# A two-layer decoder trunk on one core: the order of the router's query chunks and the first expert picks, and the table of ring slots

## The chip, the cores and the metric

The kernel is one program on one core of a Trainium2 chip. The metric is the device time of an execution in microseconds (us). The engines are named as the profile names them: PE (TensorE, matmuls), DVE (VectorE), ACT (ScalarE), POOL (GpSimd, which here issues the gathers) and SP (SyncE, which issues the weight loads).

## The reference, cut to what matters

Two layers over 256 tokens of 1024 features, in float32. Each layer has a token-mixing half (adaLN-modulated RMSNorm, a combined input projection, sliding-window and stick-breaking attention, gated merge, output projection) and a PEER half, on which the change bears:

```python
h2 = rms_norm(x, norm2_g[l]) * (1.0 + scale2) + shift2
x = x + gate2 * peer_ffn(h2, peer_wq[l], peer_subkeys[l], peer_u[l], peer_v[l])

def peer_ffn(h, w_q, sub_keys, u, v):
    q = (h @ w_q).reshape(B, S, PEER_HEADS, 2, PEER_HALF)           # 8 heads, 2 halves of 128
    sk = jnp.einsum('bshpd,hpnd->bshpn', q, sub_keys)               # 128 sub-keys each
    top_s, top_i = lax.top_k(sk, PEER_TOPK)                         # 16 of each half
    cand_s = top_s[..., 0, :, None] + top_s[..., 1, None, :]        # 256 candidates
    best_s, best_pos = lax.top_k(cand_s, PEER_TOPK)                 # 16 experts per head and token
    gates = jax.nn.softmax(best_s, axis=-1)
    ...
    act = gelu(einsum('tkd,td->tk', take(u, idx), h))               # 128 experts per token
    return einsum('tk,tkd->td', gates * act, take(v, idx))
```

A token thus needs 128 rows of u and 128 rows of v per layer, which it alone chooses.

## The kernel before

Features lie on the 128 partitions for the dense part. The weights of each layer come as a stream of 128-column chunks of 512 KB, loaded by SP: 50 that are split in a high and a low part, then 16 query chunks (N_WQ) of the router, used as they are. A pair of query chunks gives one head.

The PEER half goes by tokens: partition = token. There are two halves of 128 tokens and 8 heads, so 16 units (UNITS); unit u is head u % 8 of token half u // 8, and has 16 picks. Pick n (0 to 255) is one expert for each of 128 tokens. For each pick:

- POOL gathers its 128 rows (u and v of an expert stand side by side, 2048 floats) by an indirect DMA into one of 14 slots (gather(n), L1567; here called fetch n). Which slot is SLOT_OF[n].
- DVE multiplies the u half with h2 and sums (pick_dots, L1367), four picks to a group (GROUP_OF; the last 16 picks in smaller groups).
- ACT applies GELU to the four results (pick_gelu, L989), DVE multiplies them with the softmax gates (pick_weights, L1382), ACT makes a diagonal matrix of each (pick_diag, L998).
- PE adds diagonal times the v half into PSUM (add_pick, L785), and signals slot_done: the slot is free for the next fetch that SLOT_OF gives it.

POOL issues the fetches in the order 0 to 255, each behind its own wait, so a fetch that waits holds those behind it. What a fetch waits for depends on its slot: on the pick that used the slot before; on the first use of slots 8 to 13 (tile late) on the end of the dense part; of slots 0, 1, 6 and 7 on the query chunks whose weights are parked in those bytes (PARK_AT): chunks 4 and 5 in slot 0, 6 and 7 in slot 1, 8 and 9 in slot 6, 10 and 11 in slot 7; of slots 4 and 5, which hold h2 by features (B_H), on h2tok_done, the second transposition of h2 (h2_by_tokens(1), L764). It writes into the PSUM tile acc, so it comes behind the last query chunk. Each unit also needs its indices (index_done).

The router's work: PE multiplies a query chunk (query_chunk, L727), ACT evacuates it (query_store, L913); when a pair is there, PE multiplies with the sub-keys (head_subkeys, L775), ACT evacuates the scores (store_subkeys, L976). DVE takes the top 16 of a unit in four parts (topk_part: two sub-key parts, pair sums, record with indices), LOOK units ahead of the picks. ACT makes the softmax exponential of a unit (pick_exp, L982, with a table load before and after), and DVE divides by its sum (unit_gates, L1374) ahead of the unit's first dots.

Each engine runs its own list, written out by hand. In the kernel before, PE does query chunks 0 to 7 first and the other eight behind groups of picks (WQ_BEHIND, HEAD_BEHIND); the second transposition follows group 10, that is pick 43. The slot table opens with a ring of ten slots (OPENING), then eleven and twelve, and has all fourteen from fetch 56.

Of the kernel before, what the change touches and what calls it, by code (L numbers as in the profile page):

```python
# [71 lines left out]
AHEAD_WQ = 8  # L72
WQ_BEHIND = {0: 8, 1: 9, 3: 10, 4: 11, 6: 12, 7: 13, 9: 14, 10: 15}
HEAD_BEHIND = {0: 3, 2: 4, 5: 5, 8: 6}
LAST_WQ = 10
LOOK = 2
# [19 lines left out]
EVACS = E_SK  # L96
# [9 lines left out]
RING = 14  # L106
LATE = 6
RING_BIG = RING - LATE
OPENING = [8, 9, 10, 11, 12, 13, 2, 3, 0, 1, 8, 9, 10, 11, 12, 13, 2, 3, 6,
           0, 1, 8, 9, 10, 11, 12, 13, 2, 3, 6, 0, 7]  # L110
TWELVE = [1, 8, 9, 10, 11, 12, 13, 2, 3, 6, 0, 7]
CYCLE = [4, 5] + TWELVE
SLOT_OF = (OPENING + TWELVE * 2 + [r for n, r in sorted(
    (RING * t + CYCLE.index(r) - (2 * min(t, 4) if r == 8 else 0), r)
    for r in range(RING) for t in range(SLOTS // RING))])[:SLOTS]
# [106 lines left out]
def build(nc, depth, consts, stream, ada, ada_pairs, subkeys, params, xT, cB, pos, final_g, pairs, outT):  # L222
    with ExitStack() as ctx:
# [346 lines left out]
        def _(pe):  # L570
# [221 lines left out]
            for L in range(depth):  # L792
# [47 lines left out]
                for c in range(2, AHEAD_WQ):  # L840
                    query_chunk(L, c)
                    if c == 2:
                        head_subkeys(L, 0)
                    elif c == 3:
                        head_subkeys(L, 1)
                    elif c == 6:
                        head_subkeys(L, 2)
                    if c == H2TOK_WQ:
                        h2_by_tokens(0)
                for g, (lo, hi) in enumerate(GROUP_OF):  # L850
                    for n in range(lo, hi):
                        add_pick(L, n)
                        if n == EARLY:
                            turn(L, 0, B_YT0)
                        if n == EARLY + 24:
                            ssq_half(L, 0)
                    if g in HEAD_BEHIND:
                        head_subkeys(L, HEAD_BEHIND[g])
                    if g in WQ_BEHIND:
                        query_chunk(L, WQ_BEHIND[g])  # L860
                    if g == LAST_WQ:
                        head_subkeys(L, 7)
                        pe.wait_ge(acc_free, nth(L, EVACS, EVACS + 2))
                        h2_by_tokens(1)
# [5 lines left out]
        def _(act):  # L870
# [134 lines left out]
            for L in range(depth):  # L1005
# [77 lines left out]
                for c in range(2, AHEAD_WQ - 1):  # L1083
# [5 lines left out]
                    elif c == 6:  # L1089
                        store_subkeys(L, 2)  # L1090
                    if c == EXP_WQ:
                        pick_exp(L, 0)
                for g in range(GROUPS):
                    pick_gelu(L, g)
                    pick_diag(L, g)
                    if g == 0:
                        query_store(L, AHEAD_WQ - 1)
                    elif g - 1 in WQ_BEHIND and g - 1 != LAST_WQ:
                        query_store(L, WQ_BEHIND[g - 1])
                    if g - 1 in HEAD_BEHIND:  # L1100
                        store_subkeys(L, HEAD_BEHIND[g - 1])
                    if g == LAST_WQ:
                        query_store(L, N_WQ - 1)
                        store_subkeys(L, 7)
# [33 lines left out]
        def _(dve):  # L1138
# [272 lines left out]
            for L in range(depth):  # L1411
# [65 lines left out]
                for u in range(2):  # L1477
                    scores_in(L, u)
                    for part in range(4 if u == 0 else 3):
                        topk_part(L, u, part)  # L1480
                dve.wait_ge(ada_free, nth(L, N_ADA, N_ADA2))
# [3 lines left out]
                for u in range(UNITS):  # L1485
                    unit_gates(L, u)
                    for q, g in enumerate(g for g in range(GROUPS) if GROUP_OF[g][0] // PICKS == u):
                        pick_dots(L, g)
                        if u == 0:
                            pick_weights(L, g)  # L1490
                        if g == 0:
                            topk_part(L, 1, 3)
# [4 lines left out]
                        if u:  # L1497
# [152 lines left out]
```

## Time and profile before

| | before |
|---|---|
| time, median of 3 runs | 1767.21 us (1766.72 to 1767.52) |
| profiled execution | 1767.52 us, its span 1765.7 us |
| PE busy | 1481.7 us (84%) |
| DVE busy | 1288.1 us (73%) |
| ACT busy | 545.4 us (31%) |
| POOL busy | 507.1 us (29%) |
| HBM read | 661.01 MB, 375 GB/s over the span |
| indirect DMAs | 282 into big, 230 into late |

The span is from the first to the last instruction of the profiled execution; the execution's own time is 1.8 us longer. Matmuls are pipelined, so a busy PE is not PE at its peak. A chain of waits is followed back from the last instruction. In the rows below, a timeline row has the start, the time, engine, line, operation, tiles, and in brackets the idle time ahead of it with what ended it. A float32 matmul is recorded as two instructions. Layer 0's PEER half runs from about 220 to 895 us of the span, layer 1's from about 1083 to the end.

### The profile page before, as it was taken

What the parts mean: (1) busy time and instruction counts of PE and PEld (TensorE: products, weight loads), DVE (VectorE), ACT (ScalarE), POOL (GpSimd) and SP (SyncE); (2) the same over time, 40 slices, a digit from 0 to 9 for tenths busy, and PEclk for the clock granted to TensorE, in tenths of its full rate; (3) what the DMA queues carried; (4) which work ended last, traced back from release to release, by engine and by line L of the source; (5) the groups of instructions that cost most, each with busy time, mean ns of one, the idle gap of its engine ahead of it and who ended that gap; (6) DMA issues with size and microseconds to landing.
All of it is one profiled execution on the core that took longest, in us unless ns stands there. A gap on an engine that the chain in (4) does not pass through costs nothing.

```text
span 1765.7 us, 17211 instructions
## 1 busy us (share of the span) xinstructions
PE 1481.7 (84%) x5752; PEld 879.6 (50%) x5752; DVE 1288.1 (73%) x2991; ACT 545.4 (31%) x1255; POOL 507.1 (29%) x556
## 2 busy tenths in 40 slices
PE   2999999987777878778889999999877777777787
PEld 2999976543333333233378998655333333333333
DVE  7898877667677676676579885876766766777755
ACT  3565432222222223222246663322222222222222
POOL 0000023342433334333200000343433334333330
PEclk8999999998999999998999999999999989989999
DMA  9777799999999999999957765999999999999995
GB/s 387 269 270 253 271 413 421 421 421 421 421 421 422 421 421 421 421 421 421 421 218 269 249 213 204 421 421 421 421 421 421 421 422 421 421 421 422 422 421 213
DMA packets 102616, 663.19 MB, mean 376 GB/s; under 512 B 11776, under 2 KB 11904, under 8 KB 31488
## 3 DMA queue, kind: packets, MB, share of 16 engines
q0 software_dynamic: 79488, 578.85, 79.7%
q1 hardware_dynamic: 23040, 83.26, 13.4%
q8 instruction: 45, 0.74, 0.2%
q14 instruction: 43, 0.35, 0.0%
HBM read 661.01 MB, written 1.05 MB: 375 GB/s over the span
## 4 chain that ended last, share of the span: by engine, by line
DMA 45%; PE 40%; DVE 11%; issue 2%; ACT 2%; SPq 1%; POOL 0%; DVEq 0%; ACTq 0%
DMA big<-pairs,big 32%; PE yac L785 16%; DMA late<-pairs,big 12%; PE acc L481 7%; PE pg L481 5%; PE acc L727 4%; DVE big L1367 2%; PE acc L651 1%; DVE big L1184 1%; DVE big L1250 1%; DVE wsp L460 1%; ACT big L998 1%; DVE big L1249 1%; DMA big<-ada 1%; PE yac L720 1%
## 5 line engine op out<-in xcount | busy, mean ns | idle before, releaser
L785 PE MATMUL yac<-big 128*128 128x512 f32 x1128 | 544.3, 631 | 100.1 <-ACT big L998 100.0
L785 PE MATMUL yac<-late,big 128*128 128x512 f32 x920 | 446.5, 632 | 123.4 <-ACT big L998 114.2
L785 PEld LDWEIGHTS yac<-big 128*128 128x128 f32 x1128 | 223.6, 202 | 402.4 <-issue 264.1
L1567 POOL DMA_INDIRECT big<-pairs,big x282 | 267.6, 949 | 405.9 <-PE yac L785 345.4
L785 PEld LDWEIGHTS yac<-late,big 128*128 128x128 f32 x920 | 178.4, 200 | 375.2 <-issue 213.0
L1567 POOL DMA_INDIRECT late<-pairs,big x230 | 217.9, 947 | 449.7 <-PE yac L785 357.4
L1367 DVE CUSTOM_DVE_ANT_0 big<-big,acc 128x1024 f32<-128x1024 f32 x148 | 179.5, 1220 | 116.0 <-DMA big<-pairs,big 115.7
L989 ACT ACTIVATE big<-big 128x4 f32<-128x4 f32 (+1 forms) x138 | 28.3, 205 | 684.1 <-DVE big L1367 684.0
L998 ACT ACTIVATE big<-con,big 128x128 f32<-128x128 f32 x512 | 164.7, 390 | 232.9 <-DVE big L1382 227.7
L1367 DVE CUSTOM_DVE_ANT_0 big<-big,pg 128x1024 f32<-128x1024 f32 x134 | 162.0, 1219 | 83.6 <-DMA big<-pairs,big 82.8
L1367 DVE CUSTOM_DVE_ANT_0 late<-late,pg 128x1024 f32<-128x1024 f32 x122 | 147.4, 1219 | 71.6 <-DMA late<-pairs,big 71.1
L1367 DVE CUSTOM_DVE_ANT_0 late<-late,acc 128x1024 f32<-128x1024 f32 x108 | 131.0, 1220 | 72.4 <-DMA late<-pairs,big 72.0
L481 PE MATMUL acc<-hs,wsp 128*128 128x256 f32 x1344 | 171.5, 285 | 0.0
L481 PEld LDWEIGHTS acc<-hs,wsp 128*128 128x128 f32 x1344 | 163.6, 191 | 4.8 <-issue 4.0
L453 ACT ACTIVATE wsp<-raw 128x1024 fp32r<-128x1024 f32 x100 | 104.9, 1056 | 94.3 <-PE acc L481 58.6
L460 DVE TENSOR_TENSOR wsp<-raw,wsp 128x1024 fp32r<-128x1024 f32 x100 | 121.8, 1221 | 16.7 <-ACT wsp L453 16.1
L1184 DVE CUSTOM_DVE_ANT_0 big<-big 128x1024 f32<-128x1024 f32 x96 | 116.4, 1220 | 13.9 <-DMA big<-ada_pairs 9.1
L1541 POOL DMA_DIRECT2D big<-ada_pairs x40 | 21.4, 536 | 364.4 <-DVE big L1184 331.9
L481 PE MATMUL pg<-hs,wsp 128*128 128x256 f32 x768 | 96.4, 285 | 5.8 <-DVE hs L1178 5.8
L481 PEld LDWEIGHTS pg<-hs,wsp 128*128 128x128 f32 x768 | 93.6, 191 | 7.1 <-issue 6.5
L1249 DVE MAX8 big<-big 128x8 f32<-128x128 f32 (+1 forms) x192 | 64.9, 338 | 18.0 <-ACT big L922 7.7
L727 PE MATMUL acc<-big 128*128 128x256 f32 x288 | 64.5, 379 | 0.0
(151 smaller groups left out, 1183.9 us busy)
## 6 DMA issues: line engine op xcount, KB each, us to landing
raw<-stream SPq DMA_DIRECT2D x114, 512.0 KB
big<-ada_pairs POOLq DMA_DIRECT2D x40, 1024.0 KB, 7.7
big<-stream SPq DMA_DIRECT2D x18, 512.0 KB, 8.0
big<-ada SPq DMA_DIRECT2D x16, 512.0 KB, 13.6
big<-pairs,big POOLq DMA_INDIRECT x282, 21.8
late<-pairs,big POOLq DMA_INDIRECT x230
big<-subkeys SPq DMA_DIRECT2D x2, 1024.0 KB, 13.3
x<-xT SPq DMA_DIRECT2D x1, 1024.0 KB, 10.3
```

What stands on the lines that cost most here:

```text
L453: nc.scalar.activation(split(L, m, 0, 0, CH), chunk_raw(L, m), ACT.Copy).then_inc(hi_done, 1)
L460: nc.vector.tensor_tensor(split(L, m, 1, 0, CH), chunk_raw(L, m), split(L, m, 0, 0, CH).bitcast(F32), ALU.subtract).then_inc(split_done, 1)
L481: mm = pe.matmul(out, split(L, m, a, k * P, (k + 1) * P), hs[:, b, k * T:(k + 1) * T], start=(k == k0 and n == 0), stop=(k == k1 - 1 and n ...
L727: mm = pe.matmul(out, chunk_raw(L, M_WQ + c)[:, k * P:(k + 1) * P], col(B_H + k * T + t0, t1 - t0), start=(k == 0), stop=(k == KD - 1))
L785: mm = pe.matmul(yac[:, 2 * t + w, :], diag(n), row(L, n)[:, D + w * 512:D + (w + 1) * 512], start=(n % (SLOTS // TT) == 0), stop=(n % (SL ...
L989: nc_act.activation(col(Q_ACT + n, end - n), col(Q_DOT + n, end - n), ACT.Gelu).then_inc(gelu_done, 1)
L998: nc_act.activation(diag(n), ident, ACT.Copy, scale=col(Q_ACT + n)).then_inc(diag_done, 1)
L1184: return v.tensor_tensor_reduce(w, w, cact, 1.0, 0.0, ALU.mult, ALU.add, out)
L1249: d.link(v.max(best, values))
L1367: ins = v.tensor_tensor_reduce(row(L, n)[:, 0:D], row(L, n)[:, 0:D], h2, 1.0, 0.0, ALU.mult, ALU.add, col(Q_DOT + n))
L1541: pool.dma_start(adab(a % SA, AP * CH), ada_pairs[n // AP, :, :]).then_inc(ada_in[a // AP % AB], 16)
L1567: g.indirect_dma_start(row(L, n), None, pairs, bass.IndirectOffsetOnAxis(ap=col(Q_IDX + n).bitcast(U32), axis=0)).then_inc(row_in[SLOT_OF[ ...
```

## The change

The lists of PE, ACT and DVE and the slot table are changed. PE now does all sixteen query chunks ahead of pick 16, with picks 0 to 3, 4 to 7, 8 to 11 and 12 to 15 behind chunks 7, 9, 11 and 13; head 7 and the second transposition follow chunk 15. ACT follows the same order. DVE finishes unit 1 ahead of the first dots, does the parts of unit 2 between the first groups, and stays three units ahead (LOOK) where it stayed two. The slot table opens with twelve slots (FIRST), and has all fourteen from fetch 26.

```diff
--- before.py
+++ after.py
@@ -69,11 +69,9 @@
 ADA_UNIT = 13
 H2TOK_WQ = 3
 EXP_WQ = 4
-AHEAD_WQ = 8
-WQ_BEHIND = {0: 8, 1: 9, 3: 10, 4: 11, 6: 12, 7: 13, 9: 14, 10: 15}
-HEAD_BEHIND = {0: 3, 2: 4, 5: 5, 8: 6}
-LAST_WQ = 10
-LOOK = 2
+GELU_WQ = (6, 8, 10, 12)
+PICKS_WQ = (7, 9, 11, 13)
+LOOK = 3
 SA = 4
 AP = 2
 AB = SA // AP
@@ -106,13 +104,11 @@
 RING = 14
 LATE = 6
 RING_BIG = RING - LATE
-OPENING = [8, 9, 10, 11, 12, 13, 2, 3, 0, 1, 8, 9, 10, 11, 12, 13, 2, 3, 6,
-           0, 1, 8, 9, 10, 11, 12, 13, 2, 3, 6, 0, 7]
-TWELVE = [1, 8, 9, 10, 11, 12, 13, 2, 3, 6, 0, 7]
-CYCLE = [4, 5] + TWELVE
-SLOT_OF = (OPENING + TWELVE * 2 + [r for n, r in sorted(
-    (RING * t + CYCLE.index(r) - (2 * min(t, 4) if r == 8 else 0), r)
-    for r in range(RING) for t in range(SLOTS // RING))])[:SLOTS]
+FIRST = [8, 9, 10, 11, 12, 13, 2, 3, 0, 1, 6, 7]
+CYCLE = FIRST[:2] + [4, 5] + FIRST[2:]
+BRIDGE = CYCLE[:12] + FIRST[:2] + CYCLE[12:]
+LAST_CYCLE = BRIDGE[2:]
+SLOT_OF = (FIRST * 2 + CYCLE * 8 + BRIDGE + LAST_CYCLE * 8)[:SLOTS]
 USES = [[n for n in range(SLOTS) if SLOT_OF[n] == r] for r in range(RING)]
 DIAGS = 8
 GROUP = 4
@@ -837,31 +833,29 @@
                 ssq(nth(L, 2, 2), N_OUT - 2, KD)
 
                 query_first(L)
-                for c in range(2, AHEAD_WQ):
+                for c in range(2, N_WQ):
                     query_chunk(L, c)
                     if c == 2:
                         head_subkeys(L, 0)
                     elif c == 3:
                         head_subkeys(L, 1)
-                    elif c == 6:
-                        head_subkeys(L, 2)
+                    elif c >= 6 and c % 2 == 0:
+                        head_subkeys(L, c // 2 - 1)
                     if c == H2TOK_WQ:
                         h2_by_tokens(0)
-                for g, (lo, hi) in enumerate(GROUP_OF):
-                    for n in range(lo, hi):
-                        add_pick(L, n)
-                        if n == EARLY:
-                            turn(L, 0, B_YT0)
-                        if n == EARLY + 24:
-                            ssq_half(L, 0)
-                    if g in HEAD_BEHIND:
-                        head_subkeys(L, HEAD_BEHIND[g])
-                    if g in WQ_BEHIND:
-                        query_chunk(L, WQ_BEHIND[g])
-                    if g == LAST_WQ:
-                        head_subkeys(L, 7)
-                        pe.wait_ge(acc_free, nth(L, EVACS, EVACS + 2))
-                        h2_by_tokens(1)
+                    for g, step in enumerate(PICKS_WQ):
+                        if step == c:
+                            for n in range(*GROUP_OF[g]):
+                                add_pick(L, n)
+                head_subkeys(L, 7)
+                pe.wait_ge(acc_free, nth(L, EVACS, EVACS + 2))
+                h2_by_tokens(1)
+                for n in range(GROUP_OF[len(PICKS_WQ)][0], SLOTS):
+                    add_pick(L, n)
+                    if n == EARLY:
+                        turn(L, 0, B_YT0)
+                    if n == EARLY + 24:
+                        ssq_half(L, 0)
                 turn(L, 1, B_YT1)
                 ssq_half(L, 1)
 
@@ -1080,28 +1074,25 @@
                 modulated(L, 1)
                 a.clear()
                 query_first_store(L)
-                for c in range(2, AHEAD_WQ - 1):
+                for c in range(2, N_WQ):
                     query_store(L, c)
                     if c == 2:
                         store_subkeys(L, 0)
                     elif c == 3:
                         store_subkeys(L, 1)
-                    elif c == 6:
-                        store_subkeys(L, 2)
+                    elif c >= 6 and c % 2 == 0:
+                        store_subkeys(L, c // 2 - 1)
                     if c == EXP_WQ:
                         pick_exp(L, 0)
+                    for g, step in enumerate(GELU_WQ):
+                        if step == c:
+                            pick_gelu(L, g)
+                            pick_diag(L, g)
+                store_subkeys(L, 7)
                 for g in range(GROUPS):
-                    pick_gelu(L, g)
-                    pick_diag(L, g)
-                    if g == 0:
-                        query_store(L, AHEAD_WQ - 1)
-                    elif g - 1 in WQ_BEHIND and g - 1 != LAST_WQ:
-                        query_store(L, WQ_BEHIND[g - 1])
-                    if g - 1 in HEAD_BEHIND:
-                        store_subkeys(L, HEAD_BEHIND[g - 1])
-                    if g == LAST_WQ:
-                        query_store(L, N_WQ - 1)
-                        store_subkeys(L, 7)
+                    if g >= len(GELU_WQ):
+                        pick_gelu(L, g)
+                        pick_diag(L, g)
                     if g == EARLY // GROUP - 2:
 
                         act.wait_ge(slot_done, nth(L, SLOTS, SLOTS // TT))
@@ -1476,25 +1467,32 @@
                     ada_next(L, ADA_OUT + N_OUT + n)
                 for u in range(2):
                     scores_in(L, u)
-                    for part in range(4 if u == 0 else 3):
+                    for part in range(4):
                         topk_part(L, u, part)
+                unit_gates(L, 0)
+                for g in range(len(GELU_WQ)):
+                    pick_dots(L, g)
+                    pick_weights(L, g)
+                    if g < 2:
+                        if g == 0:
+                            scores_in(L, 2)
+                        topk_part(L, 2, 2 * g)
+                        topk_part(L, 2, 2 * g + 1)
                 dve.wait_ge(ada_free, nth(L, N_ADA, N_ADA2))
                 d.link(v.tensor_tensor(mod[:, 40:48], mod[:, 40:48], par[:, 40:48], ALU.add))
                 d.clear()
 
                 for u in range(UNITS):
-                    unit_gates(L, u)
+                    if u:
+                        unit_gates(L, u)
                     for q, g in enumerate(g for g in range(GROUPS) if GROUP_OF[g][0] // PICKS == u):
-                        pick_dots(L, g)
-                        if u == 0:
-                            pick_weights(L, g)
-                        if g == 0:
-                            topk_part(L, 1, 3)
+                        if g >= len(GELU_WQ):
+                            pick_dots(L, g)
                         if u + LOOK < UNITS:
                             if q == 0 and u + LOOK < 8:
                                 scores_in(L, u + LOOK)
                             topk_part(L, u + LOOK, q)
-                        if u:
+                        if g >= len(GELU_WQ):
                             pick_weights(L, g)
                         if g == EARLY // GROUP + 2:
                             dve.wait_ge(y0T_done, L + 1)
```

On PE, from query chunk 4 on (L727 and L723 are query chunks of eight matmuls, L775 and L771 head scores, L785 and L781 picks of two matmuls each). Before:

```order
L727 MATMUL acc<-big 128x256 x24
L775 MATMUL yac<-big 128x128 x4
L727 MATMUL acc<-big 128x256 x8
L785 MATMUL yac<-late,big 128x512 x8
L775 MATMUL yac<-big 128x128 x4
L727 MATMUL acc<-big 128x256 x8
L785 MATMUL yac<-late,big 128x512 x4
L785 MATMUL yac<-big 128x512 x4
L727 MATMUL acc<-big 128x256 x8
L785 MATMUL yac<-big 128x512 x4
```

Now:

```order
L723 MATMUL acc<-big 128x256 x24
L771 MATMUL yac<-big 128x128 x4
L723 MATMUL acc<-big 128x256 x8
L781 MATMUL yac<-late,big 128x512 x8
L723 MATMUL acc<-big 128x256 x8
L771 MATMUL yac<-big 128x128 x4
L723 MATMUL acc<-big 128x256 x8
L781 MATMUL yac<-late,big 128x512 x4
L781 MATMUL yac<-big 128x512 x4
L723 MATMUL acc<-big 128x256 x8
L771 MATMUL yac<-big 128x128 x4
L723 MATMUL acc<-big 128x256 x8
```

Between two groups of picks there stood one chunk, with or without a head's scores; now there stand two chunks and a head's scores, and after picks 12 to 15 two more chunks, two heads and the transposition.

On POOL, the fetches of a layer from fetch 8 on (wq_done counts query chunks, slot_done picks, h2tok_done transpositions). Before:

```order
L1567 DMA big<-pairs,big 128x2048 [waits wq_done,index_done]
L1567 DMA big<-pairs,big 128x2048 [waits wq_done]
L1567 DMA late<-pairs,big 128x2048 [waits slot_done] x6
L1567 DMA big<-pairs,big 128x2048 [waits slot_done,index_done]
L1567 DMA big<-pairs,big 128x2048 [waits slot_done]
L1567 DMA big<-pairs,big 128x2048 [waits wq_done]
```

Now:

```order
L1565 DMA big<-pairs,big 128x2048 [waits wq_done,index_done]
L1565 DMA big<-pairs,big 128x2048 [waits wq_done] x3
L1565 DMA late<-pairs,big 128x2048 [waits slot_done] x4
L1565 DMA late<-pairs,big 128x2048 [waits slot_done,index_done]
L1565 DMA late<-pairs,big 128x2048 [waits slot_done]
L1565 DMA big<-pairs,big 128x2048 [waits slot_done] x6
L1565 DMA late<-pairs,big 128x2048 [waits slot_done] x2
L1565 DMA big<-pairs,big 128x2048 [waits h2tok_done] x2
```

Fetches 10 and 11 wait for query chunks now, where they waited for picks 0 and 1, and the first use of slots 4 and 5 has moved to fetches 26 and 27.

## Rows read from the trace of the kernel before

**Rows 1.** The page: GB/s that the DMA engines moved, in 40 equal slices.

```profile
GB/s 387 269 270 253 271 413 421 421 421 421 421 421 422 421 421 421 421 421 421 421 218 269 249 213 204 421 421 421 421 421 421 421 422 421 421 421 422 422 421 213
```

**Rows 2.** The page: the chain that ended last, by line, share of the span.

```profile
DMA big<-pairs,big 32%; PE yac L785 16%; DMA late<-pairs,big 12%; PE acc L481 7%; PE pg L481 5%; PE acc L727 4%; DVE big L1367 2%; PE acc L651 1%; DVE big L1184 1%; DVE big L1250 1%; DVE wsp L460 1%; ACT big L998 1%; DVE big L1249 1%; DMA big<-ada 1%; PE yac L720 1%
```

**Rows 3.** Windows of layer 1: engines busy, clock, DMA share, GB/s.

```profile
1120.00:1140.00 20.00, 20.00 (x67) 11.70 (x66) 17.82 (x50) 7.76 (x19) 7.46 (x8) 1.00 1.01 422
...
1200.00:1220.00 20.00, 19.71 (x63) 10.95 (x61) 13.17 (x34) 5.77 (x14) 7.50 (x8) 1.00 1.01 421
```

**Rows 4.** Timeline, POOL, layer 1: start, us, engine, line, op; fetches 0, 8, 9.

```profile
1100.70 0.98 POOL L1567 DMA_INDIRECT late<-pairs,big  x1 [78.00 <-DVE big L1305]
...
1114.77 0.93 POOL L1567 DMA_INDIRECT big<-pairs,big  x1 [4.38 <-PE acc L727]
...
1122.07 0.93 POOL L1567 DMA_INDIRECT big<-pairs,big  x1 [6.37 <-PE acc L727]
```

**Rows 5.** Timeline, PE, layer 1: sub-key scores, a query chunk, four picks.

```profile
1117.29 1.05 PE L775 MATMUL yac<-big 128*128 128x128 f32 x8
...
1118.18 3.62 PE L727 MATMUL acc<-big 128*128 128x256 f32 x16
...
1121.63 7.03 PE L785 MATMUL yac<-late,big 128*128 128x512 f32 x16
...
1128.50 1.05 PE L775 MATMUL yac<-big 128*128 128x128 f32 x8
```

**Rows 6.** Timeline, DVE, layer 1: dots, record of unit 1, one sub-key part.

```profile
1114.03 1.22 DVE L1367 CUSTOM_DVE_ANT_0 late<-late,pg 128x1024 f32<-128x1024 f32 x1
...
1117.46 1.22 DVE L1367 CUSTOM_DVE_ANT_0 late<-late,pg 128x1024 f32<-128x1024 f32 x1
...
1119.18 0.17 DVE L1288 TENSOR_SCALAR big<-big 128x16 uint32<-128x16 uint32 x1
...
1122.28 0.14 DVE L1311 TENSOR_SCALAR big<-big 128x1 f32<-128x1 f32 x1
...
1129.11 0.29 DVE L1249 MAX8 big<-big 128x8 f32<-128x128 f32 x1
...
1130.80 1.22 DVE L1367 CUSTOM_DVE_ANT_0 big<-big,pg 128x1024 f32<-128x1024 f32 x1
...
1145.36 1.22 DVE L1367 CUSTOM_DVE_ANT_0 late<-late,pg 128x1024 f32<-128x1024 f32 x1 [1.26 <-DMA late<-pairs,big]
```

**Rows 7.** Timeline, end of layer 1: a dot, PE after it, the last dot.

```profile
1742.62 0.08 DVE L1367 DVE_READ_ACCUMULATOR2_ANT big<- 128x1 f32 x1
...
1743.62 3.70 PE L785 MATMUL yac<-big 128*128 128x512 f32 x8 [1.26 <-ACT big L998]
...
1751.28 1.22 DVE L1367 CUSTOM_DVE_ANT_0 big<-big,acc 128x1024 f32<-128x1024 f32 x1 [0.80 <-DMA big<-pairs,big]
```

**Rows 8.** Timeline, ACT, layer 1: the exponential of unit 1.

```profile
1122.23 1.28 ACT L982 ACT_TABLE_LOAD   x1
...
1123.74 0.19 ACT L982 ACTIVATION_READ_ACCUMULATOR big<-big 128x1 f32 x1
```

**Rows 9.** Windows of layer 0: busy time of the engines, granted clock.

```profile
428.00:429.00 1.00, 0.00 (x0) 0.00 (x0) 0.96 (x4) 0.40 (x2) 0.00 (x0) 0.66 1.02 426
...
434.00:435.00 1.00, 1.00 (x2) 0.34 (x1) 0.26 (x2) 0.00 (x0) 0.05 (x1) 0.50 0.96 401
```

**Rows 10.** Timeline, PE, layer 0: four picks begun after an idle gap.

```profile
429.06 10.15 PE L785 MATMUL yac<-big 128*128 128x512 f32 x16 [2.80 <-ACT big L998]
```

**Rows 11.** DMA issues: KB each, median us to landing.

```profile
big<-ada_pairs POOLq DMA_DIRECT2D x40, 1024.0 KB, 7.7
...
cosT<-pos SPq DMA_DIRECT2D x1, 128.0 KB, 2.2
```

**Rows 12.** Timeline of layer 0: picks of PE, a dot of DVE.

```profile
258.43 7.03 PE L785 MATMUL yac<-late,big 128*128 128x512 f32 x16
...
283.52 1.22 DVE L1367 CUSTOM_DVE_ANT_0 late<-late,pg 128x1024 f32<-128x1024 f32 x1 [1.33 <-DMA late<-pairs,big]
```


## The prediction

> **What bounds the kernel now.** I read the busy line first, then the forty slices, the chain of waits, and then the timeline of the first microseconds of each PEER phase. TensorE is busy 84% of the span, which looks like the bound and is not: in the slices the DMA engines move 421 GB/s without a break through most of both halves [rows 1], and the chain that ended last is 32% plus 12% transfers of expert rows [rows 2]. One fetch brings 128 rows of 2048 floats, 1.0486 MB; at 421 GB/s that is 2.49 us, and 512 of them are 1275 us. So a PEER phase costs the time at which its 256 fetches begin, plus 256 times 2.49, plus any time in which the DMA engines have nothing issued, plus a tail. In the 20 us windows of layer 1 the DMA share is 1.01 from the start of the phase on, while TensorE is just as full, 20.00 and 19.71 of 20 us [rows 3]. That second fact matters: in the opening TensorE has query chunks and picks to do at once, and whichever it does first, the other waits. A pick is what gives a slot of the ring back to GpSimd.
>
> **What the fetches wait for.** Today fetch 0 starts at 1100.70, fetch 8 waits for query chunk 5 (1114.77), fetch 9 for chunk 7 (1122.07) [rows 4], and fetch 10 only for pick 0. The DVE dots that waited for a landing show the landings run in a line: fetch 15 at 1145.36 [rows 6], and 2.49 us less for each one before, so fetch 0 at 1108.0, fetch 9 at 1130.4.
>
> **The change, part by part.** Only the order changes, no product, fetch or byte is added or taken away. So only new waits can cost, and only DMA idle time can be saved, of which rows 3 show none.
>
> 1. Slot table. Slots 6 and 7 now take fetches 10 and 11 (before: 18 and 31). Their bytes still hold the weights of query chunks 8 to 11, so fetch 10 waits for chunk 9, fetch 11 for chunk 11. Slots 4 and 5 take fetches 26 and 27 (before: 56 and 57), and wait for the second transposition of h2, which now follows chunk 15 and pick 15, where before it followed chunk 15 and pick 43. GpSimd issues in order, so a fetch that waits holds back all behind it.
>
> 2. TensorE's order. Durations, start to start: chunk 1121.63 − 1118.18 = 3.45; scores of a head 1118.18 − 1117.29 = 0.9; four picks 1128.50 − 1121.63 = 6.9 [rows 5]. On DVE: four dots 4.6 (three starts of 1.14 and 1.22), the record of a unit 3.2, a sub-key part 1.7 [rows 6]. From the end of a dot to the first pick 1.0 (1742.62 to 1743.62) [rows 7].
>
> The record of unit 1 now stands before the first dots: they end at 1121.4 instead of 1118.6, the first pick starts at 1122.4 instead of 1121.6. Then picks 0 to 3, chunk 8, head 3, chunk 9: 1122.4 + 6.9 + 3.45 + 0.9 + 3.45 = 1137.1. GpSimd follows 0.4 later, as it did for fetch 9. Picks 4 to 7, chunk 10, head 4, chunk 11: another 14.7, 1151.8; fetch 11 is issued at 1152.2.
>
> 3. Landing of a fetch issued to idle DMA engines. The trace has none that is quite alone. Below, issue and transfer, 0.98 + 2.49 = 3.5; above, 7.7, the median of loads of the same 1024 KB through the same engine [rows 11]. Nearest is fetch 0: 7.3 from issue to landing, with one 512 KB weight load (1.2) before it; 6.0. From the 128 KB load, 2.2 [rows 11], less its transfer 0.3, plus 0.98 and 2.49, 5.4. I take 5.9. The Trainium skill (DMA: Bandwidth & Descriptors, Anatomy of one DMA) fits 2.0 us plus bytes over 436e3; that would be 4.4 here and would take 1.5 off at each of two places per layer, 6 us of my sum.
>
> Fetch 11 thus lands at 1158.1 against 1135.4 today. Fetch 10 is not the limit: it is issued at 1137.5, lands at 1143.4.
>
> 4. What TensorE then waits for. Picks 8 to 11 need dot 11: 1158.1 + 1.2 + 1.0 = 1160.3, and TensorE has been idle since 1151.8. After an idle gap of 2.80 us the granted clock was 0.50, the lower of its two levels (1.2 GHz), from 428.3 to about 435, and 16 records took 10.15 us against 7.03 [rows 5, 9, 10]. A gap three times as long should do the same: picks 8 to 11 take 6.9 + 2.7 = 9.6 (bounds 0 and 3.1 for the addition), until 1169.9. Chunks 12 and 13 and head 5, 7.8; picks 12 to 15, 6.9; chunks 14 and 15 and head 6, 7.8: 1192.4. Evacuation and head 7, 0.6 + 1.0: 1194.0, the transposition until 1195.0. Fetch 26 issued then would land at 1200.9, against 1195.4 in the line from fetch 11: a third hole, which the next wait overtakes.
>
> 5. The second door. Fetch 30 needs slot 12 from pick 16. DVE runs the gates of unit 1 ahead of dot 16, and these need ACT's exponential of unit 1, which ACT now issues behind the scores of head 7 (before: right after the first picks). So from 1194.6: table load and exponential 1.7 [rows 8], 1196.3; gates 0.7; four dots 4.6; part of top-k 1.7; weights and diagonal until the pick 0.9: 1204.2. TensorE has again been idle 9 us; pick 16 at half clock 3.4, GpSimd 0.4, landing 5.9: fetch 30 at 1213.9, fetch 31 one slow pick later, 1217.3. Behind it DVE needs 4.6 + 3.2 + about 0.6 = 8.4 for a group and TensorE 6.9, both under the 9.96 us of four fetches, so the ring fills again and the line holds.
>
> Edits taken at nothing: the look-ahead of three units moves the same top-k work (DVE waits for landings already, [rows 6, 7]); the add of the last modulation column is 0.2 beside waits; slots 8 and 9 end with fetches 246 and 247 instead of 248 and 242, both before ACT asks at fetch 250; the weight load on SP behind chunk 13 moves from about 1201 to 1178, 0.5 MB either way. If the cover of these goes, they cost under 2 us a layer.
>
> **Sum.** Layer 1: fetch 31 lands at 1217.3 where today it is 1145.36 + 16 × 2.49 = 1185.2: 32.1 late. In layer 0 TensorE stands 863.2 earlier (258.43 for 1121.63), fetch 15 lands at 283.52 [rows 12], fetch 31 at 323.4 today and at 354.1 then: 30.7. What follows is as before. Together 62.8 on the profiled execution's 1767.5 (its span 1765.7 and 1.8 around it) is 1830.3; the median of the runs is 0.3 lower, so 1830. Bounds: without any clock loss 5.4 less per layer, and with a landing of 3.5 another 4.8 less: 1810. With 7.7 for a landing 3.6 more per layer and 1 more for the clock: 1839.
>
> **Rivals.**
> - The ring keeps the DMA engines fed past fetch 11 and only the second door costs. For it: eight to ten fetches are queued when it is reached. Then TensorE never idles at 1151.8, the transposition ends near 1186, pick 16 about 9 us later, and fetch 30 lands near 1202 against 1182.7: 19 per layer, 1805. Against it: ten fetches last from 1108 to 1130, and chunk 11 is done at 1151.8.
> - The ring does not fill again. At half clock a pick takes 3.4, more than 2.49, and a gap of a few us is enough to get there [rows 9, 10]; today slots in reserve hide that. After the opening there are none at first. Three such drops in a layer at 3.1 each: 1849.
> - The DMA never starves, no change: 1767. It needs both waits for weights to be over before 1128.
> - Faster. Fetch 255 lands at 1751.28 [rows 7], 240 fetches after fetch 15: 2.525 each, not 2.49, so a straggler among the DMA engines costs 8.4 us per layer by its end. If fourteen slots from fetch 26 on, instead of from 56, let it catch up, and no fetch starves, the kernel is up to 17 us faster, 1750. It decides only if fetch 11 is issued by about 1128; I find 1152. The Trainium skill (DMA: Bandwidth & Descriptors, Latency and other measured facts) has two of the 16 engines usually slower in traces; by that rule a deeper ring would give nothing back.
>
> **How the numbers follow.** Forecast 0.64, second door only 0.14, ring not refilled 0.14, no change 0.04, faster 0.04. Time 1830. The range 1802 to 1846 takes in the bounds and the first rival, and leaves out the last two, part of the second and a little more. Below 0.2% (3.5 us) a run cannot be told from no change: faster 0.04, same 0.04, slower 0.92.
>
> **What would show it.** Right: GB/s under 421 in two holes of each opening, about 1130 to 1155 (with one fetch in it) and a short one near 1195 to 1210, and the same 863 earlier; GpSimd waiting for chunk 11 by 14 us; TensorE idle about 8 us before picks 8 to 11 and 9 us before pick 16; DVE waiting for ACT's exponential at the gates of unit 1; the rest of both layers at 421. Wrong: fetch 11 issued before 1135, or no hole in the slices, or the holes there and the span as before.

## The result, and the profile after

The changed kernel takes 1825.76 us (median of 4 runs, 1824.09 to 1826.85) against 1767.37 us (1766.72 to 1768.02, 4 runs): 1.033 times the time before, 95% interval 1.0311 to 1.0348. It is 58.4 us slower; 62.8 was forecast. The profiled execution has a span of 1823.9 us. Bytes, products and fetches are the same; the busy times of DVE, ACT and POOL are within 1 us of before; only PE's grew, from 1481.7 to 1499.8 us, which fits the slower picks shown below, since its list of products is the same. The time went into windows in which the DMA engines move next to nothing.

The page after, GB/s in 40 slices of 45.6 us (compare [rows 1]):

```profile
GB/s 377 276 258 266 291 352 278 354 422 422 421 421 422 421 421 421 421 421 421 422 240 258 256 193 257 201 370 391 421 422 421 421 421 421 422 421 421 422 421 234
```

Three slices of the first PEER phase are low, the sixth to the eighth (352, 278, 354), and three of the second, the 26th to the 28th (201, 370, 391); the rest of both phases is 421 or 422 as before. The holes at finer grain, windows of layer 1 after, columns as in [rows 3] (last: DMA share and GB/s):

```profile
1156.00:1160.00 4.00, 4.00 (x18) 3.13 (x18) 1.19 (x4) 0.00 (x0) 0.00 (x0) 1.00 0.03 14
1160.00:1164.00 4.00, 4.00 (x24) 3.64 (x23) 1.95 (x8) 2.35 (x7) 0.00 (x0) 1.00 0.00 0
1164.00:1168.00 4.00, 4.00 (x12) 2.01 (x12) 3.72 (x13) 0.38 (x1) 0.94 (x1) 1.00 0.37 84
1168.00:1172.00 4.00, 4.00 (x13) 2.01 (x12) 3.57 (x8) 0.00 (x0) 0.00 (x0) 1.00 0.42 178
1172.00:1176.00 4.00, 4.00 (x24) 3.64 (x23) 0.00 (x0) 0.50 (x2) 0.00 (x0) 1.00 0.02 4
1176.00:1180.00 4.00, 3.30 (x16) 2.56 (x14) 0.00 (x0) 0.48 (x1) 0.42 (x1) 1.00 0.00 0
1188.00:1192.00 4.00, 4.00 (x6) 1.51 (x5) 1.96 (x3) 0.50 (x2) 2.41 (x3) 0.50 1.02 420
1220.00:1224.00 4.00, 2.03 (x16) 1.79 (x16) 0.40 (x2) 2.75 (x5) 1.38 (x2) 1.00 0.07 16
...
1234.00:1236.00 2.00, 2.00 (x3) 0.67 (x2) 1.93 (x8) 0.98 (x2) 0.94 (x1) 0.50 0.51 213
1236.00:1238.00 2.00, 2.00 (x5) 0.86 (x4) 1.93 (x7) 1.17 (x4) 0.14 (x1) 0.77 0.66 172
```

From 1156 to 1180 the DMA engines move one fetch, fetch 10, in the two middle windows, and next to nothing around it. TensorE's column (the first behind the length of the window) says that it is busy there, 4.00 of 4.00 us: from 1156.7 to 1164.5 with chunks 8 and 9 and a head's scores, until 1171.3 with picks 4 to 7, then with chunks 10 and 11 and a head's scores. At 1188 to 1192 the granted clock is 0.50. At 1220 to 1224 the DMA engines stand again, just before fetch 26 is issued, and this time TensorE is running out too, 2.03. A shallow hole (0.51 and 0.66 of the DMA engines' time) is at 1234 to 1238, around the issue of fetch 30.

The chain that ended last, by line, from the page after (compare [rows 2]):

```profile
DMA big<-pairs,big 23%; DMA late<-pairs,big 18%; PE yac L781 18%; PE acc L477 7%; PE pg L477 5%; PE acc L723 3%; DVE late L1358 2%; DVE big L1358 2%; PE acc L647 1%; DVE big L1175 1%; DVE big L1241 1%; DVE wsp L456 1%; ACT big L992 1%; DVE big L1240 1%; DMA big<-ada 1%
```

The two gather entries are 41% of a longer span where they were 44%, and TensorE's picks 18% for 16%: less of the chain is transfers, and more of it TensorE.

What the fetches of layer 1 waited for, timeline of POOL after (compare [rows 4]; everything in layer 1 is now 27.3 us later, since fetch 0 is issued at 1127.98 for 1100.70):

```profile
1127.98 0.98 POOL L1565 DMA_INDIRECT late<-pairs,big  x1 [78.00 <-DVE big L1296]
...
1149.35 0.94 POOL L1565 DMA_INDIRECT big<-pairs,big  x1 [5.92 <-PE acc L723]
1164.91 0.94 POOL L1565 DMA_INDIRECT big<-pairs,big  x1 [14.63 <-PE acc L723]
1179.58 0.94 POOL L1565 DMA_INDIRECT big<-pairs,big  x1 [13.73 <-PE acc L723]
...
1222.32 0.94 POOL L1565 DMA_INDIRECT big<-pairs,big  x1 [12.80 <-PE acc L760]
...
1234.99 0.94 POOL L1565 DMA_INDIRECT late<-pairs,big  x1 [8.01 <-PE yac L781]
```

Fetch 9 is where it was on that scale. Fetch 10 waits 14.63 us and fetch 11 another 13.73, both ended by a matmul of L723, a query chunk. Fetch 26 (12.80) is ended by L760, the second transposition, and fetch 30 (8.01) by L781, a pick. These four are the forecast's waits.

TensorE after, timeline of layer 1 (compare [rows 5]):

```profile
1149.70 7.13 PE L781 MATMUL yac<-late,big 128*128 128x512 f32 x16 [0.63 <-ACT big L992]
...
1175.68 3.62 PE L723 MATMUL acc<-big 128*128 128x256 f32 x16
1187.41 9.66 PE L781 MATMUL yac<-big 128*128 128x512 f32 x16 [8.10 <-ACT big L992]
...
1204.71 7.03 PE L781 MATMUL yac<-late,big 128*128 128x512 f32 x16
...
1230.94 6.65 PE L781 MATMUL yac<-late,big 128*128 128x512 f32 x8 [8.89 <-ACT big L992]
```

Idle gaps of 8.10 and 8.89 us stand ahead of picks 8 to 11 and of pick 16. The four picks behind the first gap take 9.66 us; four undisturbed ones, at 1204.71, take 7.03. Behind the second, two picks take 6.65 us.

DVE after, timelines: dot 11, the gates of unit 1, an early awaited landing and the last one of layer 1 (compare [rows 6, 7]):

```profile
1185.25 1.22 DVE L1358 CUSTOM_DVE_ANT_0 big<-big,pg 128x1024 f32<-128x1024 f32 x1 [13.68 <-DMA big<-pairs,big]
...
1223.55 0.16 DVE L1365 RECIPROCAL big<-big 128x1 f32<-128x1 f32 x1 [11.28 <-ACT big L976]
...
1269.82 1.22 DVE L1358 CUSTOM_DVE_ANT_0 big<-big,pg 128x1024 f32<-128x1024 f32 x1 [0.82 <-DMA big<-pairs,big]
...
1809.52 1.22 DVE L1358 CUSTOM_DVE_ANT_0 late<-late,acc 128x1024 f32<-128x1024 f32 x1 [0.80 <-DMA late<-pairs,big]
```

The gates (L1365) waited 11.28 us for ACT's exponential. The last dot starts at 1809.52 where it was 1751.28, 58.24 later: the tail behind it is unchanged.

### The profile page after: what moved, and what is told of

Its sections match the earlier page's. It is cut to its first block, busy times and chain, and to the rows that moved or that the text cites. A ratio compares the mean times of both kernels' runs of the same rounds, so it can differ in the third digit from the quotient of the medians.

```text
span 1823.9 us, 17199 instructions
## 1 busy us (share of the span) xinstructions
PE 1499.8 (82%) x5752; PEld 885.7 (49%) x5752; DVE 1288.4 (71%) x2991; ACT 546.2 (30%) x1255; POOL 507.1 (28%) x556
## 4 chain that ended last, share of the span: by engine, by line
DMA 42%; PE 40%; DVE 12%; issue 3%; ACT 2%; SPq 1%; POOL 0%; DVEq 0%; ACTq 0%; POOLq 0%
DMA big<-pairs,big 23%; DMA late<-pairs,big 18%; PE yac L781 18%; PE acc L477 7%; PE pg L477 5%; PE acc L723 3%; DVE late L1358 2%; DVE big L1358 2%; PE acc L647 1%; DVE big L1175 1%; DVE big L1241 1%; DVE wsp L456 1%; ACT big L992 1%; DVE big L1240 1%; DMA big<-ada 1%
## 5 line engine op out<-in xcount | busy, mean ns | idle before, releaser
L781 PE MATMUL yac<-big 128*128 128x512 f32 x1136 | 556.1, 642 | 144.0 <-ACT big L992 143.9
L781 PE MATMUL yac<-late,big 128*128 128x512 f32 x912 | 447.1, 641 | 120.5 <-ACT big L992 120.5
L781 PEld LDWEIGHTS yac<-big 128*128 128x128 f32 x1136 | 227.5, 205 | 463.7 <-issue 268.6
L781 PEld LDWEIGHTS yac<-late,big 128*128 128x128 f32 x912 | 181.6, 204 | 372.6 <-issue 210.6
L1358 DVE CUSTOM_DVE_ANT_0 big<-big,acc 128x1024 f32<-128x1024 f32 x144 | 174.8, 1220 | 118.0 <-DMA big<-pairs,big 117.7
L983 ACT ACTIVATE big<-big 128x4 f32<-128x4 f32 (+1 forms) x138 | 28.3, 205 | 704.5 <-DVE big L1358 704.5
L1358 DVE CUSTOM_DVE_ANT_0 big<-big,pg 128x1024 f32<-128x1024 f32 x140 | 167.7, 1218 | 93.4 <-DMA big<-pairs,big 93.1
L1358 DVE CUSTOM_DVE_ANT_0 late<-late,acc 128x1024 f32<-128x1024 f32 x112 | 135.9, 1220 | 83.7 <-DMA late<-pairs,big 83.5
L1358 DVE CUSTOM_DVE_ANT_0 late<-late,pg 128x1024 f32<-128x1024 f32 x116 | 139.5, 1219 | 70.6 <-DMA late<-pairs,big 70.2
L456 DVE TENSOR_TENSOR wsp<-raw,wsp 128x1024 fp32r<-128x1024 f32 x100 | 121.8, 1220 | 16.7 <-ACT wsp L449 16.2
L723 PE MATMUL acc<-big 128*128 128x256 f32 x288 | 64.5, 379 | 0.0
```

The costliest lines, as they stand in the source:

```text
L456: nc.vector.tensor_tensor(split(L, m, 1, 0, CH), chunk_raw(L, m), split(L, m, 0, 0, CH).bitcast(F32), ALU.subtract).then_inc(split_done, 1)
L723: mm = pe.matmul(out, chunk_raw(L, M_WQ + c)[:, k * P:(k + 1) * P], col(B_H + k * T + t0, t1 - t0), start=(k == 0), stop=(k == KD - 1))
L781: mm = pe.matmul(yac[:, 2 * t + w, :], diag(n), row(L, n)[:, D + w * 512:D + (w + 1) * 512], start=(n % (SLOTS // TT) == 0), stop=(n % (SL ...
L983: nc_act.activation(col(Q_ACT + n, end - n), col(Q_DOT + n, end - n), ACT.Gelu).then_inc(gelu_done, 1)
L1358: ins = v.tensor_tensor_reduce(row(L, n)[:, 0:D], row(L, n)[:, 0:D], h2, 1.0, 0.0, ALU.mult, ALU.add, col(Q_DOT + n))
```

## Where the time is, experiment by experiment

Two theories stood against each other: that two doors (waits that hold the line of fetches) cost, fetch 11's wait for query chunk 11 and then pick 16's wait for ACT's exponential behind a late transposition; and that one part of the change alone does it, the slot table or TensorE's order. "Late" below is against the kernel before, in one layer.

**Another slot table.** Slots 6 and 7 are given out when their chunks are done, at fetches 14 and 19. The rest of the table moves with them; slots 4 and 5 go to fetches 28 and 29, from 26 and 27.

```diff
-SLOT_OF = (FIRST * 2 + CYCLE * 8 + BRIDGE + LAST_CYCLE * 8)[:SLOTS]
+TEN = FIRST[:10]
+ROUND = [8, 9, 10, 11, 6, 12, 4, 5, 13, 2, 3, 7, 0, 1]
+SLOT_OF = (TEN + [8, 9, 10, 11, 6, 12, 13, 2, 3, 7, 0, 1] + ROUND * 17)[:SLOTS]
```

> The changed kernel with another slot table: slots 6 and 7 are taken by fetches 14 and 19, by when their query chunks are done, not by 10 and 11. Theory (two doors): the first hole in the DMA traffic, before fetch 11, goes; picks 8 to 11 start right behind chunk 11, the transposition ends 10 us earlier, and only the second door is left, about 22 us per layer at fetch 31, less 2 to 3 given back by the slower DMA engine: 1806 us. Rival (TensorE's order alone costs, whatever the table): within 5 us of the changed kernel's 1826. Rival (the table alone costs): near 1767 to 1775.

Measured: 1804.56 us (1803.52 to 1805.80), ratio to before 1.0211 (1.0194 to 1.0228). TensorE in layer 1 of this run:

```profile
1168.08 3.60 PE L783 MATMUL yac<-big 128*128 128x512 f32 x8
...
1208.98 3.69 PE L783 MATMUL yac<-late,big 128*128 128x512 f32 x4 [8.89 <-ACT big L994]
```

Picks 8 to 11 now follow chunk 11 with no gap, at full speed; the gap of 8.89 us ahead of pick 16 is there as before. The table is worth 21.2 us, both layers together (1806 us were expected), and the second gap stays.

**The exponential of unit 1 issued early.**

```diff
+                    if c == 7:
+                        pick_exp(L, 1)
                 store_subkeys(L, 7)
...
-                    if g % 4 == 0 and g // 4 + 1 < UNITS:
+                    if g and g % 4 == 0 and g // 4 + 1 < UNITS:
```

> The changed kernel with ScalarE's exponential of unit 1 issued behind the evacuation of query chunk 7 instead of behind the scores of head 7. Theory: pick 16 starts right behind the second transposition, TensorE has no second idle gap, and then fetch 26, issued at the end of the transposition, sets the line instead of fetch 30: 4 us less per layer, about 1817 us. Rival (the exponential was not what pick 16 waited for): within 1 us of 1826. Rival (it was the whole second hole): 10 us less per layer, 1806.

Measured: 1819.30 us (1817.92 to 1820.21), ratio 1.029 (1.0272 to 1.0307). Only 6.5 us, though TensorE's second gap is gone:

```profile
1220.54 3.70 PE L781 MATMUL yac<-late,big 128*128 128x512 f32 x8 [0.61 <-ACT big L992]
```

and on POOL fetch 26, with no long wait from there to fetch 36:

```profile
1220.21 0.94 POOL L1567 DMA_INDIRECT big<-pairs,big  x1 [12.80 <-PE acc L760]
```

The gap is 0.61 us, and the first one, 8.05 us, stays. The gain is small because fetch 26, which still waits 12.80 us for the transposition, sets the line as soon as pick 16 does not: a repaired wait is worth only the distance to the next one.

**Both.**

> The changed kernel with the other slot table (slots 6 and 7 from fetches 14 and 19) and with the early exponential of unit 1. Theory: what is left is TensorE's order alone: fetch 28 waits for the transposition at about 1185 on the scale of the kernel before and lands 13 us late; 1789 us. Rival (the two doors are one, and either repair gives all): the same as the better of the two single repairs, about 1806.

Measured: 1786.20 us (1785.58 to 1787.35), ratio 1.0105 (1.0089 to 1.0122). 39.6 us come back, more than 21.2 + 6.5 = 27.7: with the first door open, the second repair is worth 18.4 us and not 6.5. What is left, 18.6 us (1789 us were expected), was not taken apart further. It holds TensorE's order, DVE's order and the look-ahead. The expectation put it down to one wait, that of fetch 28 for the transposition. The trace has that wait, 9.37 us, but fetches 14, 19 and 24 wait too, 6.86, 6.86 and 8.58 us, and the DMA engines have dips around each of them, the deepest two here (POOL, then windows):

```profile
1191.66 0.94 POOL L1569 DMA_INDIRECT big<-pairs,big  x1 [9.37 <-PE acc L762]
```

```profile
1176.00:1180.00 4.00, 4.00 (x10) 1.71 (x9) 3.72 (x14) 0.00 (x0) 2.24 (x3) 1.00 0.53 162
...
1188.00:1192.00 4.00, 2.92 (x22) 2.22 (x20) 1.18 (x5) 1.53 (x5) 0.34 (x1) 1.00 0.25 102
```

**The old slot table under the new order.**

> The changed kernel's engine orders with the slot table of the kernel before (ring of ten, eleven and twelve slots, slots 4 and 5 only from fetch 56). Theory: the first hole is gone, but fetch 27 now waits for pick 16, which stands behind all query chunks and the exponential: about 28 us late per layer, so 1818 to 1823 us, hardly better than the changed kernel. Rival (the new table is the culprit): under 1790.

Measured: 1817.09 us (1815.41 to 1819.62), ratio 1.0277 (1.0259 to 1.0294). It lies just under the 1818 to 1823 us expected. So taking the new table back gives 8.7 us, less than the other table gives. The table is not the culprit by itself: under the new order the old one is short of slots, since it has ten and then eleven and holds slots 4 and 5 back until fetch 56, and fetch 27 has to wait for pick 16, 22.05 us in layer 1:

```profile
1221.49 0.94 POOL L1567 DMA_INDIRECT big<-pairs,big  x1 [22.05 <-PE yac L783]
```

**The clock.** Nine matmuls of constants, which do no part of the computation, in each of TensorE's two gaps:

```diff
+                            if g == 2:
+                                pe.wait_ge(sk_taken, nth(L, 8, 4))
+                                keep_busy(3)
...
+                pe.wait_ge(sk_taken, nth(L, 8, 7))
+                keep_busy(2)
```

> The changed kernel with nine matmuls of constants into an unused PSUM bank in each of TensorE's two idle gaps of 8 to 9 us per layer (before picks 8 to 11 and before pick 16); they do no part of the computation. Theory: the granted clock stays at full, picks 8 to 11 take 6.9 us instead of 9.6 and pick 16 1.7 instead of 3.4; 5 to 6 us less per layer, about 1814 us. Rival (the slow picks are not the clock's doing, or lie beside other waits): within 2 us of 1826.

Measured: 1817.03 us (1814.77 to 1819.60), ratio 1.0279 (1.0262 to 1.0296), 8.7 us faster than the changed kernel; 11 to 12 were expected. The granted clock is 1.00 and the four picks take 7.13 us:

```profile
1172.87 7.89 PE L790 MATMUL yac<-con 128*128 128x512 f32 x18
1181.09 7.13 PE L781 MATMUL yac<-big 128*128 128x512 f32 x16 [0.34 <-ACT big L1002]
...
1222.10 3.70 PE L781 MATMUL yac<-late,big 128*128 128x512 f32 x8 [1.17 <-ACT big L1002]
```

and on POOL fetches 0 and 30:

```profile
1121.70 0.98 POOL L1575 DMA_INDIRECT late<-pairs,big  x1 [76.36 <-DVE big L1306]
...
1224.36 0.93 POOL L1575 DMA_INDIRECT late<-pairs,big  x1 [6.23 <-PE yac L781]
```

Fetch 30 is issued 102.66 us behind fetch 0 where it was 107.01 in the changed kernel: 4.35 us earlier, and twice that, for two layers, is the 8.7 us. The term exists and is smaller than I priced it, 4.35 us for 5.4 per layer.

**The look-ahead alone.** The kernel before with LOOK = 3 and all of unit 3 behind group 3, where the changed kernel has it too:

> The kernel before with the look-ahead of three units alone: unit 2 between the groups of unit 0 as before, all of unit 3 behind group 3, and three units ahead from there. Theory (the look-ahead moves work that lies beside other waits): within 2 us of 1767.4. Rival (9.8 us of top-k in one piece delay the dots of group 4 in the opening, where the ring has least to spare): 3 to 8 us slower per layer, 1773 to 1783.

Measured: 1769.17 us (10 runs, 1767.46 to 1774.00), ratio 1.0013 (1.0004 to 1.0022): 1.8 us slower, inside the first theory's bound. The mechanism of the rival is there, though. The fetch that follows pick 16 waits longer in the opening, timeline of POOL in layer 1:

```profile
1160.01 0.98 POOL L1575 DMA_INDIRECT late<-pairs,big  x1 [0.78 <-PE yac L785]
1173.58 0.94 POOL L1575 DMA_INDIRECT big<-pairs,big  x1 [12.58 <-PE yac L785]
```

and in the kernel before, the same fetch, 27:

```profile
1163.40 0.94 POOL L1567 DMA_INDIRECT big<-pairs,big  x1 [4.23 <-PE yac L785]
```

12.58 us of waiting for pick 16 against 4.23. So four parts in one piece use up some of the opening's slack, and little of that reaches the end.

**What a drained ring costs.** The kernel before with one more wait ahead of fetch 60, or of fetch 180, of each layer: until pick 59, or 179, is done.

```diff
+                    if n == 60:
+                        pool.wait_ge(slot_done, L * SLOTS + n)
```

> The kernel before, but GpSimd holds fetch 60 of each layer until pick 59 is done, so that the ring drains once. Theory: from the landing of fetch 59 a dot of 1.2, 1.0 to the pick, four picks of 6.9 to 10 by the clock, 0.4 and a landing of 5.6 pass, 15 to 18 us instead of 2.49: 12.6 to 15.7 late behind it. If a hole gives back what the landing line has fallen behind 2.49 us per fetch, only what was lost by fetch 60 (1 to 2 us per layer) can come back: 22 to 30 us slower in all, 1790 to 1797 us.

> The same hole at fetch 180 of each layer, where the line has fallen 5 to 7 us behind 2.49 us per fetch. If a hole gives that back, this run is 8 to 10 us faster than the one with the hole at fetch 60. Rival (the slower engine's line is itself shifted by the whole hole, nothing comes back): the same as with the hole at fetch 60, within 2 us.

Measured: 1801.68 us (1801.27 to 1804.22), ratio 1.0197 (1.018 to 1.0214), and 1795.71 us (1792.80 to 1796.09), ratio 1.0155 (1.0138 to 1.0172). The first is 33.7 us slower where I had 22 to 30. In layer 0 of the run with fetch 60 held:

```profile
394.64 1.22 DVE L1367 CUSTOM_DVE_ANT_0 late<-late,pg 128x1024 f32<-128x1024 f32 x1 [1.23 <-DMA late<-pairs,big]
...
399.26 7.11 PE L785 MATMUL yac<-big 128*128 128x512 f32 x12 [4.77 <-ACT big L998]
...
408.37 0.94 POOL L1567 DMA_INDIRECT late<-pairs,big  x1 [31.10 <-PE yac L785]
...
413.95 1.22 DVE L1367 CUSTOM_DVE_ANT_0 late<-late,pg 128x1024 f32<-128x1024 f32 x1 [15.18 <-DMA late<-pairs,big]
...
417.05 1.22 DVE L1367 CUSTOM_DVE_ANT_0 late<-late,pg 128x1024 f32<-128x1024 f32 x1 [1.86 <-DMA late<-pairs,big]
```

From the landing of fetch 59 to that of fetch 61 it is 22.41 us for 4.98: 17.4 late. I had left out the part of top-k that DVE does between the last dot of a group and its weights; it puts 3.4 us between the end of the dot (395.9) and the first pick, not 1.0. At the end of the layer the landings are 16.7 late (905.38 − 889.80, and 1.1 for the earlier start of this run's line). With fetch 180 held the hole is 14.9 and the end 13.5 late in layer 0, 16.7 and 16.7 in layer 1. So of a hole at most 1.4 us come back, though by fetch 179 the line had fallen 6.0 and 5.6 us behind since fetch 15 in the kernel before. The 6.0 us between the two runs are neither the 8 to 10 of the first theory nor the under 2 of its rival; 4.3 of them are the holes' own size, 35.9 against 31.6 in the two layers together, and the rest was not traced.

**Why the landings run at 2.525 and not 2.49 us per fetch.** The lag, 8.3 us over the last 240 fetches of layer 1 (605.92 − 240 × 2.49; the prediction has 8.4), grows in steps of about 0.9 us, one in some 27 fetches. In the kernel before, the end of the layer shows what it consists of:

```profile
1748.00:1750.00 2.00, 1.49 (x4) 0.77 (x5) 1.20 (x3) 0.69 (x2) 0.00 (x0) 1.00 0.07 29
```

Dots still wait for landings here [rows 7], but the 16 DMA engines are busy 0.07 of the time on average and move 29 GB/s. One engine alone would be 0.06 and 26 GB/s. So about one of the sixteen is still at work when the others are done: the straggler of the prediction is in the trace. Why it falls behind is another question. I suspected instruction loads on one of the DMA engines.

```diff
+                    for j in range(16 if g < GROUPS - 10 else 0):
+                        nc_act.activation(col(B_SMALL + 184 + (16 * g + j) % 64), one, ACT.Copy)
```

> The kernel before with 16 one-column copies on ScalarE behind the diagonals of each of the first 59 groups, 1888 instructions in all, into bytes that nothing reads. ScalarE has 7 us of idle time per group, so they delay no pick. Theory (the landings fall behind 2.49 us per fetch because one DMA engine also loads instructions): 1888 instructions are 11% more, the landing line falls behind by some 0.9 us more about seven times over both layers, 1771 to 1775 us. Rival (the slower engine is slow by itself): 1767 to 1768.

Measured: 1767.33 us (10 runs), ratio 0.9997 (0.9988 to 1.0007). The queue did get 15 more packets, page of this run:

```profile
q8 instruction: 45, 0.74, 0.2%
q14 instruction: 58, 0.48, 0.1%
```

The same for TensorE's instructions, and its control:

```diff
+                    for _ in range(16 if 12 <= g < 32 else 0):
+                        pe.matmul(yac[0:1, 3, 0:1], ident[:, 0:1], con[:, 0:1], start=True, stop=True)
```

> The kernel before with 16 one-column matmuls of constants behind each of the groups 12 to 31 (640 in all), into a PSUM bank that is free there; no part of the computation. A float32 matmul is four recorded instructions, so that is 2560 more on TensorE. Theory (the landings fall behind because one DMA engine also loads TensorE's instructions, the queue with 45 packets of 16 KB): about 10 packets more, the landing line of each layer falls behind by 4 to 5 us more between fetches 50 and 130, about 1776 us. Rival (the slower DMA engine has nothing to do with instructions): the packets come, the line and the time stay, 1767 to 1768.

> Control for the run with the one-column matmuls: two matmuls of 512 columns behind the same groups, 1.7 us of TensorE per group but only 80 matmuls and 320 instructions in all. If TensorE's time matters, it is slower by as much as that run or more; if only instructions matter, within 1.5 us of the kernel before; if neither does, both are at 1767 to 1768.

Measured: 1765.82 us, ratio 0.9993 (0.9984 to 1.0002), and 1765.88 us, ratio 0.9989 (0.998 to 0.9998), 11 runs each. Ten more packets came (55 for 45), and no time with them. Both runs are a tenth of a per cent under the kernel before, and the control's interval just leaves out 1; that is less than the 0.2% which the prediction took as the least that can be told, and its cause is not shown. The page of the run with the one-column matmuls:

```profile
q8 instruction: 55, 0.90, 0.2%
q14 instruction: 43, 0.35, 0.1%
```

More packets on either queue make no more steps, which speaks against both as their cause. What makes them stays open.

## Why the prediction was right, and what it had off

All on the scale of layer 1 before, so with 27.28 us taken off the rows of after.

- Fetch 10 issued at 1137.6 (forecast 1137.5), fetch 11 at 1152.3 (1152.2). Both waits are for query chunks, and the forecast worked them out from chunk, head and pick durations.
- Landing of a fetch issued to idle DMA engines: 5.7 us (issue 1179.58, dot 1185.25), 5.6 to 5.8 in the two runs with a held fetch; forecast 5.9, between bounds of 3.5 and 7.7. The 5.9 was chosen between two indirect readings, 6.0 and 5.4, and that it fits so well is in part luck. By the Trainium skill's fit (DMA: Bandwidth & Descriptors, Anatomy of one DMA) an estimate is 4.4; GpSimd's own 0.94 for the issue is in the 5.7, and the measurement decides.
- Picks 8 to 11 began at 1160.1 (1160.3) and took 9.66 (9.6); the transposition ended at 1194.8 (1195.0).
- The exponential as the thing the gates wait for: seen as such, 11.28 us. Pick 16 at 1203.7 (1204.2), fetch 30 issued at 1207.7 (1208.0).
- The ring refilled. The first landing that a dot waited for behind the opening, fetch 41, is at 1242.5; forecast 1217.3 + 10 × 2.49 = 1242.2. In layer 0, 378.3 against 379.0.
- The rivals: "only the second door costs" fell with GpSimd's wait of 13.73 for a chunk. "Ring not refilled" fell with slices back at 421. No change and faster fell with the holes.

The term that was most mis-sized is the line of the kernel before, and with it layer 0. I forecast 30.7 and 32.1 us per layer; the last dots are 27.5 and 31.0 later. Two things are in that.

First, I wrote of the weight load behind chunk 13 "0.5 MB either way". It is not. Timeline of the kernel before: the load in layer 0, and the dot of fetch 43 in layer 0 and in layer 1, which has no such load:

```profile
339.21 0.33 SPq L499 DMA_DIRECT2D raw<-stream  x1
...
354.98 1.22 DVE L1367 CUSTOM_DVE_ANT_0 big<-big,pg 128x1024 f32<-128x1024 f32 x1 [1.27 <-DMA big<-pairs,big]
...
1215.62 1.22 DVE L1367 CUSTOM_DVE_ANT_0 big<-big,pg 128x1024 f32<-128x1024 f32 x1 [1.25 <-DMA big<-pairs,big]
```

And the load in layer 0 after:

```profile
314.18 0.33 SPq L495 DMA_DIRECT2D raw<-stream  x1
```

The two dots waited for their landing. Less 28 × 2.49, they give 285.26 and 1145.90 at fetch 15, where [rows 12] has 283.52 and [rows 6] 1145.36: the line of layer 0 has fallen 1.7 behind by then, that of layer 1 only 0.5. A 512 KB load at 421 GB/s is 1.25 us, which is the difference. After the change the load is issued at 314.18, ahead of the hole before fetch 26, and the hole swallows it. That explanation is argued from the times, not tested by moving the load.

Second, between fetch 41 and the end both layers win back 0.8 to 0.9 us: 28.3 late at fetch 41 and 27.5 at the last in layer 0, 31.9 and 31.0 in layer 1. The rival "faster" had a straggler catch up; the size of that here is under a microsecond, and the runs with a held fetch show 0 to 1.4.

Layer 0 in sum: 30.7 − 1.7 (line before) − 0.7 (fetch 41 earlier than forecast) − 0.8 = 27.5. Layer 1: 32.1 − 0.5 + 0.3 − 0.9 = 31.0.

Two smaller terms were off as well. The clock was put at 5.4 us per layer, and filling the gaps gave 4.35 back. And the look-ahead, which the prediction took at nothing because it moves the same work, costs 1.8 us alone in the kernel before, within the 2 us a layer that the prediction allowed for.

## What to carry to other kernels

When one stream of transfers is the bound, order the other engines by one question: which instruction gives back the buffer that the next transfer needs, and can it be reached before the transfers in flight run out? A table that hands out a buffer in program order must not name one early whose release is far down another engine's list, since the issuing queue is in order and everything behind it waits as well. And price a repair against the next wait: here two repairs gave 21.2 and 6.5 us alone and 39.6 together.

## What the runs showed of the hardware

- A 1 MB gather issued to idle DMA engines landed 5.6 to 5.8 us after the start of its issue (5.7 in the changed kernel, 5.6 and 5.8 with fetches 60 and 180 held in layer 0); in a full queue each costs 2.49 us at 421 GB/s.
- Four picks behind a gap of 8.1 us, at a granted clock of 0.50 to begin with, took 9.66 us for 7.03; with matmuls of constants in the gap the clock was 1.00 and they took 7.13.
- 10 and 15 more packets of instructions (0.16 and 0.13 MB) cost no time that could be measured in a kernel whose gathers run at 421 GB/s.
- The landings of a saturated gather stream fall behind the mean rate in steps of about 0.9 us, 8.3 us over 240 fetches, and at its end about one of 16 DMA engines (busy share 0.07, 29 GB/s) is still at work. The cause of the steps is open; a pause in the stream gave at most 1.4 us back.
